# Weights cast to bf16 scratch in DRAM during earlier stages, in an eight-core diffusion-backbone layer

### Which function is being tuned?

```python
hx = _rmsnorm(x, norm1_g) * (1.0 + sc1) + sh1
px = _proj(hx, w_in, _PART_NAMES)             # q_a k_a v_a o_a gates_a q_b k_b v_b merge
hx_a = _mlstm_bidir(...)                      # chunkwise scan in both directions
na_x = _neighbourhood_attention(...)          # "natten" below
ha = _rmsnorm(hx_a, g_norm) * sigmoid(px['o_a'])
g_a, g_b = split(sigmoid(px['merge']), 2)
mix = (g_a * (ha @ w_a) + g_b * (na_x @ w_b)) @ w_o
x_new = x + g1 * mix
hx2 = _rmsnorm(x_new, norm2_g) * (1.0 + sc2) + sh2
out = x_new + g2 * ((silu(hx2 @ w_g) * (hx2 @ w_u)) @ w_d)
```

### What was edited?

Twelve casting DMAs from DRAM to new bf16 scratch tensors in DRAM are issued by GpSimd during natten (`W5m`, `W5`, `Wa`, `Wb`, `Wo`; 1 MB of bf16 each), one every 8 attention items, and twelve more during the readout of scan (`Wg`, `Wu`, `Wd`), one every two to three chunks. The loads of the stages then are contiguous bf16 loads on SyncE's queue, and the tiles in SBUF have the layout of a piece. In merge the loads are reordered (`na` tiles first, weights between the activations) and the four `na` turns come ahead of `gate_o(0)`.

```diff
 # gates
-            @block.gpsimd
-            def pool_prog(po):
-                for c in range(4):
-                    po.dma_start(out=g.W5m[:, :, c * 512:(c + 1) * 512], in_=g.w_in[...]).then_inc(g.s_w5m[c], 16)
...
+                for c in range(4):
+                    sp.wait_ge(g.s_b5m[c], 16)
+                    sp.dma_start(out=g.W5m[:, c].rearrange("p k n -> p (k n)"), in_=g.B5m[c]).then_inc(g.s_w5m[c], 16)
...
 # scan, readout, GpSimd
+CAST_AT = [5 * q // 2 + 1 for q in range(12)]
+
+def cast_ffn_weights(g, po, q):
+    if q < 8:
+        a, b = FF_PIECES[q // 2]
+        dst, src, sem = ((g.Bg, g.w_g, g.s_bg), (g.Bu, g.w_u, g.s_bu))[q % 2]
+        po.dma_start(out=dst[q // 2].rearrange("p (k n) -> p k n", k=8), in_=src[:, a * 128:b * 128].rearrange("(k p) n -> p k n", p=128)).then_inc(sem[q // 2], 16)
+    else:
+        a, b = FD_PIECES[q - 8]
+        po.dma_start(out=g.Bd[:, a * 1024:b * 1024].rearrange("p (m n) -> p m n", n=1024), in_=g.w_d[a * 128:b * 128, :].rearrange("(m p) n -> p m n", p=128)).then_inc(g.s_bd, 16)
...
                     for d in (1, 0):
                         po.tensor_tensor(out=weighted(k, d), in0=Vx[:, k % 4], ...).then_inc(s_vw, 1)
+                    if k in CAST_AT:
+                        cast_ffn_weights(g, po, CAST_AT.index(k))
...
 # natten, GpSimd
+                for q in range(12):
+                    po.wait_ge(s_pv, 20 + 8 * q)
+                    if q < 4:
+                        po.dma_start(out=pk(g.B5m[q]), in_=kp(g.w_in[:, 6176 + q * 512:6688 + q * 512])).then_inc(g.s_b5m[q], 16)
+                    elif q < 6:
+                        po.dma_start(out=pk(g.B5o[q - 4]), in_=kp(g.w_in[:, 512 * q:512 * q + 512])).then_inc(g.s_b5o, 16)
+                    else:
+                        dst, src = ((g.Ba, g.w_a), (g.Bb, g.w_b), (g.Bo, g.w_o))[(q - 6) // 2]
+                        po.dma_start(out=pk(dst[q % 2]), in_=kp(src[:, (q % 2) * 512:(q % 2 + 1) * 512])).then_inc(g.s_bab, 16)
...
 # merge, SyncE (GpSimd's eight casting loads are gone)
+                load_na(0)
+                load_na(1)
                 load_hx(0)
+                sp.wait_ge(g.s_b5o, 32)
+                load_w(W5, g.B5o, 0, s_w5o)
                 load_h(0)
+                load_w(W5, g.B5o, 1, s_w5o)
                 load_h(1)
                 sp.dma_start(out=gA[:], ...)
                 for k, row in enumerate((g1B, scB, shB)):
                     sp.dma_start(out=row[:], ...)
+                load_na(2)
+                load_na(3)
                 load_h(2)
                 load_h(3)
-                load_na(0)
-                load_na(1)
+                sp.wait_ge(g.s_bab, 96)
+                load_w(Wa, g.Ba, 0, s_wa)
+                load_w(Wb, g.Bb, 0, s_wb)
                 load_sg(0)
-                load_na(2)
-                load_na(3)
+                load_w(Wa, g.Ba, 1, s_wa)
+                load_w(Wb, g.Bb, 1, s_wb)
+                for h in range(2):
+                    load_w(Wo, g.Bo, h, s_wo)
...
 # merge, TensorE (VectorE's copies of na move in the same way)
+                for s in range(4):
+                    turn_tile('na', s)
                 gate_o(0)
                 turn_tile('ha', 2)
                 turn_tile('ha', 3)
-                for s in range(4):
-                    turn_tile('na', s)
...
 # ffn, SyncE (GpSimd's ten casting loads are gone)
+                def load_piece(p):
+                    sp.wait_ge(g.s_bg[p], 16)
+                    sp.dma_start(out=Wg[p][:].rearrange("p k n -> p (k n)"), in_=g.Bg[p]).then_inc(s_wgu[p], 16)
+                    sp.wait_ge(g.s_bu[p], 16)
+                    sp.dma_start(out=Wu[p][:].rearrange("p k n -> p (k n)"), in_=g.Bu[p]).then_inc(s_wgu[p], 16)
+
                 load_h(0)
+                load_piece(0)
+                load_piece(1)
                 sp.dma_start(out=g2B[:], ...)
+                load_piece(2)
+                load_piece(3)
+                sp.wait_ge(g.s_bd, 64)
+                for a in (0, 11):
+                    sp.dma_start(out=Wd[:, a:a + 11, :].rearrange("p m n -> p (m n)"), in_=g.Bd[:, a * 1024:(a + 11) * 1024]).then_inc(s_wd, 16)
```

More of the change, by code:

```diff
@@ L564, in stage_gates @@
         with nc.Block() as block:
-            @block.gpsimd
-            def pool_prog(po):
-                for c in range(4):
-                    po.dma_start(out=g.W5m[:, :, c * 512:(c + 1) * 512], in_=g.w_in[:, 6176 + c * 512:6688 + c * 512].rearrange("(k p) n -> p k n", p=128)).then_inc(g.s_w5m[c], 16)
             @block.sync
@@ L905, in merge_gate @@
                     for kc in range(8):
-                        mm = pe.matmul(gate_slot(u)[:], lhsT=g.W5m[:, kc, n * 128:(n + 1) * 128], rhs=hxT[:, i % 2, :, kc, :], start=(kc == 0), stop=(kc == 7))
+                        mm = pe.matmul(gate_slot(u)[:], lhsT=g.W5m[:, n // 4, kc, (n % 4) * 128:(n % 4 + 1) * 128], rhs=hxT[:, i % 2, :, kc, :], start=(kc == 0), stop=(kc == 7))
                     mm.then_inc(s_mu, 1)
@@ L1232, in pool_prog @@
                     po.tensor_tensor(out=BM[:, h], in0=Bias[:, h].unsqueeze(1).to_broadcast([128, 3, 384]), in1=Mk[:, 3:6], op=ALU.add).then_inc(s_bm, 1)
+                kp = lambda v: v.rearrange("(k p) n -> p k n", p=128)
+                pk = lambda v: v.rearrange("p (k n) -> p k n", k=8)
+                for q in range(12):
[7 more added lines that the diff above has]
+                        po.dma_start(out=pk(dst[q % 2]), in_=kp(src[:, (q % 2) * 512:(q % 2 + 1) * 512])).then_inc(g.s_bab, 16)
             @block.sync
@@ L1461, in gate_o @@
                 turned('ha', 4 * i + s - 2)
+    for s in range(4):
+        turned('na', s)
     gate_o(0)
@@ L1465, in merge_uses @@
     turned('ha', 3)
-    for s in range(4):
-        turned('na', s)
     for i in range(NGRP):
@@ L1515, in stage_merge @@
         sb = lambda name, shape, dt=F32: ps.enter_context(nc.sbuf_tensor(name, list(shape), dt))
-        W5, Wa, Wb, Wo = [sb(n, [128, 8, 1024], BF16) for n in ("W5", "Wa", "Wb", "Wo")]
+        W5, Wa, Wb, Wo = [sb(n, [128, 2, 8, 512], BF16) for n in ("W5", "Wa", "Wb", "Wo")]
         gA, g1B, scB, shB = [sb(n, [128, 1024]) for n in ("gA", "g1B", "scB", "shB")]
@@ L1543, in pool_prog @@
             def pool_prog(po):
[L1544 to L1551, removed]
                 def rstd_h(t):
@@ L1651, in store_hx2, with load_w @@
                     sp.dma_start(out=g.HX2T[t], in_=hx2T[:, t % 2].rearrange("p k t -> p (k t)")).then_inc(s_hst[t % 2], 16)
+                def load_w(W, src, h, sem):
+                    sp.dma_start(out=W[:, h].rearrange("p k n -> p (k n)"), in_=src[h]).then_inc(sem[h], 16)
+                load_na(0)
+                load_na(1)
                 load_hx(0)
+                sp.wait_ge(g.s_b5o, 32)
+                load_w(W5, g.B5o, 0, s_w5o)
                 load_h(0)
+                load_w(W5, g.B5o, 1, s_w5o)
                 load_h(1)
@@ L1735, in gate_o @@
                             for kc in range(8):
-                                mm = pe.matmul(b[:], lhsT=hxT[:, s, kc, :], rhs=W5[:, kc, h * 512:(h + 1) * 512], start=(kc == 0), stop=(kc == 7))
+                                mm = pe.matmul(b[:], lhsT=hxT[:, s, kc, :], rhs=W5[:, h, kc, :], start=(kc == 0), stop=(kc == 7))
                             mm.then_inc(s_mm, 1)
@@ L1751, in pe_prog @@
                         for dc in range(8):
-                            mm = pe.matmul(b[:], lhsT=Wa[:, dc, n * 128:(n + 1) * 128], rhs=haT[:, dc, :], start=(dc == 0), stop=(dc == 7))
+                            mm = pe.matmul(b[:], lhsT=Wa[:, n // 4, dc, (n % 4) * 128:(n % 4 + 1) * 128], rhs=haT[:, dc, :], start=(dc == 0), stop=(dc == 7))
                         mm.then_inc(s_mm, 1)
@@ L1758, in pe_prog @@
                         for dc in range(8):
-                            mm = pe.matmul(b[:], lhsT=Wb[:, dc, n * 128:(n + 1) * 128], rhs=naT[:, dc, :], start=(dc == 0), stop=(dc == 7))
+                            mm = pe.matmul(b[:], lhsT=Wb[:, n // 4, dc, (n % 4) * 128:(n % 4 + 1) * 128], rhs=naT[:, dc, :], start=(dc == 0), stop=(dc == 7))
                         mm.then_inc(s_mm, 1)
@@ L1770, in pe_prog @@
                         for kc in range(8):
-                            mm = pe.matmul(b[:], lhsT=mixT[:, kc, s * 128:(s + 1) * 128], rhs=Wo[:, kc, h * 512:(h + 1) * 512], start=(kc == 0), stop=(kc == 7))
+                            mm = pe.matmul(b[:], lhsT=mixT[:, kc, s * 128:(s + 1) * 128], rhs=Wo[:, h, kc, :], start=(kc == 0), stop=(kc == 7))
                         mm.then_inc(s_mm, 1)
@@ L1875, in scale_x @@
                     ve.scalar_tensor_tensor(out=tX[:, t % 2, :], in0=xt[:, t % 4, :], scalar=xst[:, t % 2, 2:3], in1=scB[:], op0=ALU.mult, op1=ALU.mult).then_inc(s_x2, 1)
+                for s in range(4):
+                    copy_na(s)
                 ve.wait_ge(s_row, 64)
@@ L1885, in vec_prog @@
                 gate_h(3)
-                for s in range(4):
-                    copy_na(s)
```

(22 more changed lines are left out.)

### Where does the old version spend its time?

How to read it: one execution, slowest core, us unless ns; L and a number is a source line. 1 busy time by engine, 2 the same in 40 slices (tenths; PEclk the granted TensorE clock), 3 DMA queues, 4 the chain that set the end, 5 groups by cost and what they waited for, 6 DMA issues and landing times. The chain is left out here.

```text
span 3426.0 us, 65942 instructions; the slowest of 8 cores (3390.5 to 3426.0 us)
## 1 busy us (share of the span) xinstructions
PE 3025.3 (88%) x21869; PEld 1506.9 (44%) x21869; DVE 1457.9 (43%) x3312; ACT 1307.1 (38%) x2827; POOL 1161.6 (34%) x928
## 2 busy tenths in 40 slices
PE   2699999999989996788883699999589999999999
PEld 1244444444546664344441344444234444444444
DVE  1255555555634443568782366656411111111111
ACT  1154444456669895465552233333010011001100
POOL 1043434343640000454442378888601100110011
PEclk7899999999989998899996799999789999999999
DMA  8936454347743334864446744544493101110111
GB/s 206 168 98 170 148 163 143 118 128 180 198 134 106 122 125 75 258 219 159 147 144 161 165 152 170 199 167 160 123 174 91 44 25 56 62 44 25 56 50 38
DMA packets 229096, 442.89 MB, mean 129 GB/s; under 512 B 20416, under 2 KB 99296, under 8 KB 227744
## 3 DMA queue, kind: packets, MB, share of 16 engines
q1 hardware_dynamic: 192960, 396.07, 35.6%
q0 software_dynamic: 35808, 42.60, 9.1%
HBM read 328.95 MB, written 152.25 MB: 140 GB/s over the span
## 5 line engine op out<-in xcount | busy, mean ns | idle before, releaser
L339 PE MATMUL pP<-ARB,hxT 128*128 128x512 bf16 x1920 | 436.9, 381 | 14.7 <-DVE spare L469 14.7
L339 PE MATMUL pP<-WA,hxT 128*128 128x512 bf16 (+1 forms) x2112 | 385.2, 334 | 42.3 <-DMA WA<-w_in 28.1
L2034 ACT ACTIVATE sgl<-pG 128x512 f32<-128x512 f32 x176 | 105.1, 597 | 775.3 <-PE pG L2009 775.3
L1970 POOL TENSOR_TENSOR xo<-xo,z 128x512 f32<-128x512 f32 x64 | 80.9, 1264 | 865.1 <-DVE z L2052 865.1
L2009 PE MATMUL pG<-hx2T,Wg 128*128 128x512 bf16 x1408 | 336.0, 382 | 36.4 <-DMA Wu<-w_u 36.4
L2046 DVE TENSOR_TENSOR actT<-pU,sgl 128x512 bf16<-128x512 f32 x176 | 121.7, 692 | 527.5 <-PE pU L2014 527.5
L2014 PE MATMUL pU<-hx2T,Wu 128*128 128x512 bf16 x1408 | 334.4, 380 | 0.0
L2025 PE MATMUL pO<-Wd,actT 128*128 128x512 bf16 x1408 | 305.2, 379 | 3.8 <-DMA Wd<-w_d 3.8
L339 PEld LDWEIGHTS pP<-ARB,hxT 128*128 128x128 bf16 x1920 | 184.1, 98 | 234.4 <-issue 26.1
L339 PEld LDWEIGHTS pP<-WA,hxT 128*128 128x128 bf16 x2112 | 173.9, 98 | 238.3 <-issue 57.6
L906 PE MATMUL pMg<-hxTm,W5m 128*128 128x512 bf16 x1024 | 247.1, 385 | 28.3 <-ACT GT L1012 15.3
(11 more groups left out here) (228 smaller groups left out, 5068.1 us busy)
## 6 DMA issues: line engine op xcount, KB each, us to landing
xt<-x SPq DMA_DIRECT2D x96, 512.0 KB, 5.5
ARW<-w_mod SPq DMA_DIRECT2D x12, 2048.0 KB, 10.2
Vr<-VA SPq DMA_DIRECT2D x67, 258.0 KB, 8.5
VA<-VAo SPq DMA_DIRECT2D x66, 258.0 KB, 3.6
SG<-GT SPq DMA_DIRECT2D x32, 512.0 KB, 5.3
HS<-H SPq DMA_DIRECT2D x32, 512.0 KB, 3.1
Ht<-HS SPq DMA_DIRECT2D x32, 512.0 KB, 6.0
sgT<-SG SPq DMA_DIRECT2D x8, 2048.0 KB, 7.9
```

Source lines behind the costliest of these rows:

```text
L339: mm = pe.matmul(bank[:, 0:w], lhsT=hxT[:, T % RING, kc, :], rhs=WA(u.kind)[:, kc, c0:c0 + w], start=(kc == 0), stop=(kc == 7))
L2034: ac.activation(out=sgl[:, q % 3, :], in_=pG[q % 3][:], func=AF.Silu).then_inc(s_sil, 1)
```

### How fast was the old version?

| what | value |
|---|---|
| median of 3 runs | 3418.73 us (3416.15 to 3772.91) |
| the profiled execution, its own time | 3427.55 us |
| its span, slowest core | 3426.0 us |
| spans of the 8 cores | 3390.5 to 3426.0 us |
| PE busy | 3025.3 us (88%) |
| DVE, ACT, POOL busy | 1457.9, 1307.1, 1161.6 us |
| software DMA queue (q0, GpSimd's) | 35808 packets, 42.60 MB, 9.1% of 16 engines' span |
| hardware DMA queue (q1, SyncE's) | 192960 packets, 396.07 MB, 35.6% |
| PE waits put down to `W<-w_in` (merge) | 69.2 us, 2 times |
| PE waits put down to `Wu<-w_u` (ffn) | 36.4 us, 2 times |
| PE wait for `Wd<-w_d` (ffn) | 3.8 us |
| PE wait for `hxTm<-HXT` (scan) | 12.5 us |

### Faster or slower?

Run time went up by 0.7%.

The changed kernel took 3441.24 us (median of 4 runs, 3441.19 to 3444.28) against 3417.48 us before; the ratio is 1.007, with a 95% interval of 1.0055 to 1.0084. It is slower by 0.7%. One number of before (3772.91 us) stems from a disturbed run and is left out of the ratio.

A forecast was written before the change was run, and what follows sets the result against it. TensorE was taken as busy for 88% of the span, so only its idle waits for weights at stage starts could go. Sum: 3418.7 - 39 - 19 - 3 + 8, about 3366 us, range 3338 to 3402.

The forecast's parts named there:

- Start of merge: From scan's end to merge's first `y`: weight waits go, `rstd` and scaling for `ha` tiles limit; 39 us gained, not 69.
- Start of ffn: At ffn's first matmul: 13 us of the first weight wait and both small waits go, 19 us gained.
- Scan: In scan: the 12.5 us wait for `hxTm` shrinks by about 3 us, since `W5m` lands earlier.
- In natten TensorE and ScalarE are the limit and casts are hidden.: In natten: casts issued there were charged no time, since TensorE and ScalarE set the pace.
- Readout: In the readout: casts lift DMA share from 0.41 to about 0.89; loads four chunks ahead, 8 us charged, part as merge backlog.
- The strongest way to the other side: In readout and merge: casts take twice the engine time, starve loads, 32 chunks at 3 us more each; about 3450 us, slower.

### Why was the prediction wrong?

The prediction was 3366 us with a range of 3338 to 3402; measured were 3441 us, slower by 0.7% instead of faster by 1.5%. Its gains came true in size; a cost in natten that it put at nothing and one in the readout that it put at 8 us took them back and more.

- *Start of merge, 39 us gained, limited by the chain that makes the `ha` tiles rather than by weights.* Right in size, in part by luck. From the last matmul of scan to the first branch product core 3 took 105.3 us before and 66.7 after, 38.6 less. The `ha` chain was indeed the last limit, but two of its parts were off and cancelled: the small rows that it needs landed 22 us behind the stage's first load instead of 31 us before, where hardly any gain was expected, and the first `y` came 34 us behind them, not 20 to 25. On the mean of the 8 cores the gain was 33 us. The loads ran at 311 GB/s, not at the 220 that were assumed.
- *Start of ffn, 19 us.* Right in size (its terms, 13, 3.3 and 3.8 us, add up to 20): 12.6 us at the start and 8.6 us behind it, where the small waits for weights (4.8 and 2.0 us) went as well. With only the casts in the readout and the new loads of ffn the start took 55.1 us instead of 68.9 (means of 8 cores).
- *Scan, 3 us off the wait for `hxTm`, since `W5m` lands earlier.* The state part became 2.0 us shorter, but the wait did not shrink: 13.5 us on core 3, 13.0 before.
- *"In natten TensorE and ScalarE are the limit and casts are hidden."* This is the step that failed. Natten took 403.0 instead of 354.6 us, mean of 8 cores, and this is the main cause of the outcome: 48 us, more than either gain. With natten's casts and the new merge alone natten took 402.0 us; with the casts of natten taken back and those of the readout kept, 354.3. It is true that TensorE was full there (45.00 of 45 us), but that left out a chain of transfers with a deadline. Natten works in eight blocks of 16 items. The loads of the next block's values (`Vt`) cannot start before item 5, take 16 us at a DMA share near 0.3, the stores of the results (`NA`) come behind them in the same queue, and both must land by the block's end. Time on the DMA engines that casts take inside this chain delays it beyond its slack. TensorE then stood idle for up to 5.5 us behind each of the six blocks that hold casts, and behind the one looked at closely it worked at a granted clock of 0.54 for 6 us. In all, idle time grew by 32 us and busy time by 16 us (means of 8 cores), about 8 us for each of these blocks. That it is the place of the casts in the block, and not their bytes, was shown by moving them alone. With two casts in mid-block natten took 403 us, whether they started with the `Vt` loads and the `NA` stores or both came behind the `Vt` loads. With both at the block's end it took 382 us, and the waits for `Vt` and `NA` were back at their size before the change. With one at each block's end and the rest in the last block it took 370 us, and TensorE ran 49.97 and 49.55 of 50 us at full clock in blocks with one cast. The Trainium skill, "DMA: Bandwidth & Descriptors", section "Queues, rings and completion order", says that each engine takes turns between the queues it has work for; by that rule a cast slows every transfer that it meets, and the issue of `Vt` at 22.06 instead of 15.63 us agrees.
- *A second cost of the same step.* TensorE also had waits for which the profile shows no releaser: 7.4 us on the mean of the cores instead of 0.6, and 18.2 us with both casts at the block's end, where they are what is left of the idle time. There each of the 44 longer than 1.2 us ended 1.1 to 1.6 us after a packet of the instruction queue had landed, and these packets came up to 14 us apart, not 6. That casts delay the transfer of instructions fits this; no run isolates it.
- *Readout, 8 us for a DMA share near 0.89, since the loads are four chunks ahead.* The mechanism was near, the size was not: 331.6 instead of 305.7 us, 26 us on the mean and 34 on the core that ended last, at a share of 0.76 over the whole. With only the casts in the readout and the new loads of ffn it took 332.8 us. The 0.89 divides by a window of 265 us; by the stage's 306 us it would have been 0.82. The engine time of the casts was right: the software queue took 35.4% of 350 us, 124 us of all 16 engines, and 127 were forecast. What failed is the wait put on it. The term looked at loads and left out the stores: the store of the merge gates went from 4.5 to 12.2 us and its tile has two buffers, so on core 3 ScalarE waited 24.9 us for it and TensorE 34.5 us for ScalarE (15.4 before), and the clock of the stage fell from 0.99 to 0.94. On the mean of the cores TensorE waited 14 us longer for ScalarE's gates and 6.8 us for loads of `Kr`, which it had not waited for before, and its busy time grew by 8.4 us. No run took one of these away alone, so the shares of store, loads and clock in the 26 us are read from waits and not shown by an experiment.
- *The strongest way to the other side, casts that starve the readout for about 3450 us.* The total of 3441 us was near by luck. The casts did not take twice the engine time (124 us, not twice 127), and the larger part of the cost lay in natten, which that sentence did not name.

On core 3 (start of merge, start of ffn, ffn behind it, state part, merge; then natten, readout, gates, project): gains of 38.6 + 12.6 + 8.6 + 2.0 + 1.7 = 63.5 us; costs of 48.7 + 33.6 + 0.4 + 1.7 = 84.4 us; difference 20.9 of the 21.2 us measured.

### What carries over to other kernels?

Work moved into the background of another stage is free only if it fits between the deadlines of that stage's own transfers: follow one period of its queue from issue to the instruction that needs the data, and look for the idle slot, before trusting a mean DMA share of 0.37 to 0.39. Issue background transfers in that slot and in pieces that fit it. Here one cast at each block's end instead of two in mid-block, with all the same bytes in the same stage, moved the whole kernel from 1.007 to 1.0006 of the time before. Even so it was not faster: bursts of casts, two behind each other or six in the last block, still cost TensorE waits for which the profile shows no releaser. When a wait moves from one name to another as transfers are reordered (`Vt`, `NAo`, `KB`, each about 28 to 34 us), the cause is what fills the queue, not the tile that is named. Count the stores too, since a ring of two buffers waits for their landing just as a load's reader does.

### What did the runs show of the hardware?

- The `Vt` loads, 260 KB each with a slowest dimension of 4 in DRAM, ran at a DMA share of 0.28 and 102 GB/s with nothing beside them (before, 1091 to 1101 us), in a queue that moved 226 and 237 GB/s with `QB` and `KB` loads. They left most of the engines' time unused and were no quicker for it, which made them the long part of the chain.
- A wait of TensorE of about 5 us costs more than itself: behind one of 5.46 us the granted clock was 0.54 over the next 6 us. Over the whole of natten TensorE was idle for 32 us more than before (43.2 instead of 10.9, mean of 8 cores) and busy for 16 us more with the same matmuls.
- Casting DMAs from DRAM to DRAM landed 16.1 to 16.6 us (medians) behind their issue for 1 MB of bf16 in natten and 19.4 to 25.9 us for 1.5 MB in the busier readout, while their issue took GpSimd 0.83 to 0.87 us each in natten. The twelve of natten took 19.8% of the 16 engines' time over 410 us, 81 us for 12.58 MB.
- The instruction queue shares these DMA engines. Its packets of 16 KB came some 6 us apart in natten before, and up to 14 us apart with two casts issued together; TensorE then stood for up to 6.2 us in waits with no recorded releaser, and went on 1.1 to 1.6 us after the packet had landed.
